# An up projection fed with the un-normed layer: the norm's weight and bias as two more columns, mean and deviation put in after the matmuls

**Trace summary.** One profiled execution on the slowest core, in us unless ns is written; L12 is line 12 of the kernel. 1 busy time (PEld: TensorE's weight loads), 2 busy tenths in 40 slices (PEclk: granted clock), 3 DMA queues, 4 the chain that ended last, 5 costly groups with the idle time before them and its releaser, 6 DMA issues.

```text
span 945.5 us, 15667 instructions
## 1 busy us (share of the span) xinstructions
PE 888.7 (94%) x6415; PEld 847.5 (90%) x6415; DVE 550.9 (58%) x898; ACT 446.6 (47%) x741; POOL 93.6 (10%) x171
## 2 busy tenths in 40 slices
PE   6989899989989998899999999999996999999995
PEld 5979899989989998889999899989985999999994
DVE  4785615553652554477666767666657666643444
ACT  4772725454272545454545444534433755533342
POOL 1041101000110100100000000000024000000033
PEclk9999979998998999799999999999997999999998
DMA  8455314313332521334444343354541555555451
GB/s 285 137 198 185 111 53 154 103 50 117 129 95 72 155 79 48 105 102 138 129 128 129 126 125 119 127 190 120 172 134 45 179 164 171 161 174 159 154 157 50
DMA packets 34183, 123.57 MB, mean 131 GB/s; under 512 B 4224, under 2 KB 4368, under 8 KB 33856
## 3 DMA queue, kind: packets, MB, share of 16 engines
q1 hardware_dynamic: 30816, 110.67, 37.1%
q0 software_dynamic: 3104, 11.24, 3.5%
q10 hardware_dynamic: 192, 0.66, 0.2%
HBM read 118.52 MB, written 4.04 MB: 130 GB/s over the span
## 4 chain that ended last, share of the span: by engine, by line
PE 75%; DVE 9%; ACT 9%; issue 3%; DMA 3%; POOL 1%; SPq 0%; ACTq 0%; DVEq 0%; POOLq 0%
PE ps_acc L405 18%; PE ps_acc L407 18%; PE ps_acc L406 17%; PE ps_s L578 3%; ACT whi L846 2%; DMA wraw<-in_wst 2%; DVE cv L1262 2%; DVE wlo L1213 2%; ACT prob L965 1%; PE ps_s L512 1%; PE ps_ss L407 1%; PE ps_ss L406 1%; PE ps_ss L405 1%; PE ps_acc L502 1%; PE ps_row L690 1%
## 5 line engine op out<-in xcount | busy, mean ns | idle before, releaser
L1213 DVE TENSOR_TENSOR wlo<-wraw,whi 128x1024 fp32r<-128x1024 f32 x204 | 249.4, 1225 | 217.6 <-ACT whi L846 216.9
L846 ACT CAST whi<-wraw 128x1024 fp32r<-128x1024 f32 x204 | 212.8, 1044 | 125.7 <-DMA wraw<-in_wst 125.7
L405 PE MATMUL ps_acc<-xh,whi 128*128 128x288 f32 x576 | 184.7, 321 | 9.0 <-DVE wlo L1213 8.6
L407 PE MATMUL ps_acc<-xh,wlo 128*128 128x288 f32 x576 | 176.5, 306 | 0.0
L406 PE MATMUL ps_acc<-xl,whi 128*128 128x288 f32 x576 | 175.1, 304 | 0.0
L405 PEld LDWEIGHTS ps_acc<-xh,whi 128*128 128x128 f32 x576 | 115.1, 200 | 12.1 <-DVE wlo L1213 8.6
L406 PEld LDWEIGHTS ps_acc<-xl,whi 128*128 128x128 f32 x576 | 116.2, 202 | 0.7
L407 PEld LDWEIGHTS ps_acc<-xh,wlo 128*128 128x128 f32 x576 | 114.5, 199 | 0.0
L405 PE MATMUL ps_acc<-h_h,whi 128*128 128x288 f32 x256 | 77.2, 301 | 5.9 <-DVE h_l L1663 5.8
L1262 DVE SCALAR_TENSOR_TENSOR cv<-xp,vec,cv 128x292 f32<-128x292 f32 x96 | 50.4, 525 | 49.0 <-ACT cv L911 46.6
L407 PE MATMUL ps_acc<-h_h,wlo 128*128 128x288 f32 x256 | 77.1, 301 | 0.0
(11 more groups left out here) (355 smaller groups left out, 1950.6 us busy)
## 6 DMA issues: line engine op xcount, KB each, us to landing
wraw<-in_wst SPq DMA_DIRECT2D x204, 512.0 KB, 3.6
side<-in_ukT POOLq DMA_DIRECT2D x16, 256.0 KB, 4.0
out_ssm<-s_out POOLq DMA_DIRECT2D x8, 256.0 KB, 2.5
x<-in_xT SPq DMA_DIRECT2D x2, 576.0 KB, 5.9
ax<-in_xT POOLq DMA_DIRECT2D x1, 1152.0 KB, 6.6
out_y<-d SPq DMA_DIRECT2D x4, 288.0 KB, 2.1
ckvT<-in_cacheT POOLq DMA_DIRECT2D x1, 1024.0 KB, 7.6
ckvK<-in_cacheK POOLq DMA_DIRECT2D x1, 1024.0 KB, 10.5
```

The costliest lines, as they stand in the source:

```text
L405: pe.matmul(out, w, mh, start=first, stop=False)
L407: return pe.matmul(out, wl, mh, start=False, stop=last)
L846: act.copy(whi[:, s % RING, :], wraw[:, s % RING, :]).then_inc(split_hi, 1)
L1213: tt(wlo[:, s % RING, :], wraw[:, s % RING, :], whi[:, s % RING, :].bitcast(F32), ALU.subtract).then_inc(split_lo, 1)
```

**Old kernel.**

- measured time, median of 3: 948.23 us (944.94 to 2227.36)
- profiled execution: time, and span of its trace: 947.66 us, 945.5 us
- granted TensorE clock, mean over the span: 0.962
- busy: TensorE, weight loads: 888.7 us (94%), 847.5 us (90%)
- busy: VectorE, ScalarE, GpSimd: 550.9 us (58%), 446.6 us (47%), 93.6 us (10%)
- chain that ended last: TensorE, VectorE, ScalarE: 75%, 9%, 9% of the span

**Computes.**

```python
def _layernorm(t, g, b):
    tf = t.astype(jnp.float32)
    mu = jnp.mean(tf, axis=-1, keepdims=True)
    var = jnp.mean(jnp.square(tf - mu), axis=-1, keepdims=True)
    return ((tf - mu) * lax.rsqrt(var + LN_EPS)).astype(t.dtype) * g + b
...
    mix = (g_ssm * y_ssm + g_mla * y_mla) @ lp['w_out']
    h = _layernorm(ALPHA * x + mix, lp['ln1_g'], lp['ln1_b'])
    ff = jnp.square(jax.nn.relu(h @ lp['w_up'])) @ lp['w_down']
    y = _layernorm(ALPHA * h + ff, lp['ln2_g'], lp['ln2_b'])
```

**Modification.** The up projection now reads `e_h` and `e_l`, the split of `d1 * ln1_g`, where `d1` is the layer before its mean is taken off and before it is divided by the deviation. Two columns are added to the 288: `ln1_g` and `ln1_b`, so that each chunk also yields the product of the weights with them. Behind the matmuls VectorE copies the bias column to `wb`, adds minus the mean times the weight column (`lnt` 3), and multiplies with the reciprocal of the deviation (`lnt` 5); ScalarE adds the bias within the relu, squares, and rounds to the high part. The residual, the normed `d1`, is formed in the down projection instead of the up projection. The first partial mean is taken from the first block rather than from four, and the sums over the features stand within the first chunk of `u` (`last_sums`). In the second layer norm the first partial mean and the squares are moved likewise.

```diff
+E = T + 2
...
+            def up(b, first=False):
+
+
                 wait_split(("u", b))
-            out = [open_turn(("u", b)) for b in range(2)]
-            for k in range(KB):
-                pe.wait_ge(h_lo, k + 1)
-                for b in range(2):
-                    mm = passes(out[b][:, 0:T], *part(("u", b), k), h_h[:, k, :], h_l[:, k, :], k == 0, k == 7)
-                    if k == 7:
-                        mm.then_inc(chunk_used, 1)
-            for b in range(2, FB):
-                dense(("u", b), open_turn(("u", b)), lambda k: (h_h[:, k, :], h_l[:, k, :]))
+                out = open_turn(("u", b))
+                for k in range(KB):
+                    if first:
+                        pe.wait_ge(e_lo, k + 1)
+                    mm = passes(out[:, 0:E], *part(("u", b), k), e_h[:, k, :], e_l[:, k, :], k == 0, k == 7)
+                    if first and k == 4:
+                        last_sums(0, d1, sq1)
+                mm.then_inc(chunk_used, 1)
+
+            pe.wait_ge(gb_lo, 2)
+            up(0, True)
+            for b in range(1, FB):
+                up(b)
...
+            def last_sums(n, d, sq):
+
                 wait_evac(pe, ("d", 7, 0) if n else ("o", 7))
+                pe.wait_ge(ln_run, 11 * n + 10)
+                pe.matmul(ps_s[:, 0:T], ones, lnt[:, n, 1, :], start=True, stop=False)
                 pe.matmul(ps_s[:, 0:T], ones, d[:, 7, :], start=False, stop=True).then_inc(ln_pe, 1)
+                pe.wait_ge(ln_run, 11 * n + 11)
+                pe.matmul(ps_ss[:, 0:T], ones, lnt[:, n, 2, :], start=True, stop=False)
                 pe.wait_ge(ln_sq, 8 * n + 8)
                 pe.matmul(ps_ss[:, 0:T], ones, sq[:, 7, :], start=False, stop=True).then_inc(ln_pe, 1)
...
+            def e_high(b):
+                act.activation(e_h[:, b, 0:T], d1[:, b, :], ACT.Identity, scale=v1(V_LN1G + b)).then_inc(e_hi, 1)
...
+                if b == 1:
+                    act.wait_ge(s_stored[0], 16 * GROUPS // 2)
+                    act.wait_ge(s_stored[1], 16 * GROUPS // 2)
+                    act.copy(e_h[:, :, T:T + 1], v1(V_LN1G, KB).unsqueeze(2)).then_inc(gb_hi, 1)
+                    act.copy(e_h[:, :, T + 1:E], v1(V_LN1B, KB).unsqueeze(2)).then_inc(gb_hi, 1)
+                if b >= 2:
+                    ln_square(0, d1, sq1, b - 2)
+                    e_high(b - 2)
+            ln_square(0, d1, sq1, 6)
+            e_high(6)
+            ln_square(0, d1, sq1, 7)
+            e_high(7)
+
+            def activate(b):
+
+                act.wait_ge(u_scaled, b + 1)
+                act.wait_ge(wb_done, b + 1)
+                act.activation(rl[:, b % 2, :], rl[:, b % 2, :], ACT.Relu, bias=wb[:, b % 2:b % 2 + 1]).then_inc(rl_done, 1)
+                act.wait_ge(rl_done, b + 1)
+                if b >= 2:
+                    act.wait_ge(ff_lo, b - 1)
+                act.activation(ff[:, b % 2, :], rl[:, b % 2, :], ACT.Square).then_inc(ff_sq, 1)
                 act.wait_ge(ff_sq, b + 1)
                 act.copy(ff_h[:, b, :], ff[:, b % 2, :]).then_inc(ff_hi, 1)
 
             for b in range(FB):
                 ahead(("u", b))
-                wait_used(act, ("u", b))
-                if b >= 2:
-                    act.wait_ge(ff_sq, b - 1)
-                act.activation(rl[:, b % 2, :], acc_of(("u", b))[:, 0:T], ACT.Relu).then_inc(acc_sem(("u", b)), 1)
-                if b:
-                    ff_high(b - 1)
-                if b < KB:
-                    act.wait_ge(setup_done, 2)
-                    act.wait_ge(h_lo, b + 1)
-                    act.activation(d1[:, b, :], d1[:, b, :], ACT.Identity, scale=ALPHA,
-                                   bias=lnb[:, b:b + 1]).then_inc(ah_done, 1)
-            ff_high(FB - 1)
+                if b == 0:
+                    ln_root(0)
+                activate(b)
...
+            def inverse(n):
                 dve.wait_ge(ln_std, n + 1)
-                dve.reciprocal(lnt[:, 6, :], lnt[:, 5, :]).then_inc(ln_step, 1)
-                dve.wait_ge(ln_step, 5 * n + 5)
...
-            def scaled(n, d, b, col):
-                if b >= 2:
-                    dve.wait_ge(ln_w, 6 * n + b - 1)
-                stt(d[:, b, :], d[:, b, :], v1(col + b), lnt[:, 6, :], ALU.mult, ALU.mult).then_inc(ln_z, 1)
-
-            def h_low(b):
-                dve.wait_ge(h_hi, b + 1)
-                stt(h_l[:, b, :], d1[:, b, :], v1(V_LN1B + b), h_h[:, b, :].bitcast(F32), ALU.add,
-                    ALU.subtract).then_inc(h_lo, 1)
+                dve.reciprocal(lnt[:, n, 5, :], lnt[:, n, 4, :]).then_inc(ln_step, 1)
+                dve.wait_ge(ln_step, 4 * n + 4)
+
+            def e_low(b):
+                dve.wait_ge(e_hi, b + 1)
+                stt(e_l[:, b, 0:T], d1[:, b, :], v1(V_LN1G + b), e_h[:, b, 0:T].bitcast(F32), ALU.mult,
+                    ALU.subtract).then_inc(e_lo, 1)
...
                 block_sum(0, ax, d1, b - 1)
+                if b >= 3:
+                    e_low(b - 3)
             block_sum(0, ax, d1, KB - 1)
-            moments(0, d1)
-            scaled(0, d1, 0, V_LN1G)
-            for b in range(1, KB):
-                scaled(0, d1, b, V_LN1G)
-                h_low(b - 1)
-            h_low(KB - 1)
+            for b in range(5, KB):
+                e_low(b)
+
+            def placed(b):
+
+                key = ("u", b)
+                wait_used(dve, key)
+                if b >= 2:
+                    dve.wait_ge(ff_hi, b - 1)
+                acc = acc_of(key)
+                dve.tensor_copy(wb[:, b % 2:b % 2 + 1], acc[:, T + 1:E]).then_inc(wb_done, 1)
+                stt(ff_t[:, b % 2, :], lnt[:, 0, 3, :], acc[:, T:T + 1], acc[:, 0:T], ALU.mult, ALU.add
+                    ).then_inc(acc_sem(key), 1)
+                wait_evac(dve, key)
+                tt(rl[:, b % 2, :], ff_t[:, b % 2, :], lnt[:, 0, 5, :], ALU.mult).then_inc(u_scaled, 1)
 
             def ff_low(b):
                 dve.wait_ge(ff_hi, b + 1)
                 tt(ff_l[:, b, :], ff[:, b % 2, :], ff_h[:, b, :].bitcast(F32), ALU.subtract).then_inc(ff_lo, 1)
 
             for b in range(FB):
-                key = ("u", b)
-                ahead(key)
-                wait_evac(dve, key)
-                if b >= 2:
-                    dve.wait_ge(ff_lo, b - 1)
-                tt(ff[:, b % 2, :], rl[:, b % 2, :], rl[:, b % 2, :], ALU.mult).then_inc(ff_sq, 1)
+                ahead(("u", b))
+                if b == 0:
+                    variance(0)
+                    inverse(0)
+                placed(b)
                 if b:
                     ff_low(b - 1)
             ff_low(FB - 1)
 
+            def residual(b):
+                tt(d1[:, b, :], d1[:, b, :], lnt[:, 0, 3, :], ALU.add).then_inc(ah_w, 1)
+                dve.wait_ge(ah_w, b + 1)
+                stt(d1[:, b, :], d1[:, b, :], v1(V_LN1G + b), lnt[:, 0, 5, :], ALU.mult, ALU.mult).then_inc(ah_z, 1)
+
             for b in range(KB):
                 for k in range(4):
                     ahead(("d", b, k))
-                    if b and k == 0:
-                        dve.wait_ge(ah_done, b)
-                        block_sum(1, d1, d2, b - 1)
-                    if b == 4 and k == 1:
```

More of the change, by code:

```diff
@@ L269, in layer_program @@
         mix_l = after("mix_l", [P, KB, T], F32R)
-        h_h = at("h_h", [P, KB, T], Z_XH, F32R)
-        h_l = after("h_l", [P, KB, T], F32R)
         ax = at("ax", [P, KB, T], Z_O)
@@ L277, in layer_program @@
         ff_l = at("ff_l", [P, FB, T], Z_A, F32R)
-        sq = after("sq", [P, KB, T])
-        lnt = after("lnt", [P, 7, T])
+        e_h = after("e_h", [P, KB, E], F32R)
+        e_l = after("e_l", [P, KB, E], F32R)
+        lnt = after("lnt", [P, 2, 6, T])
         lxb = after("lxb", [P, 2, T])
@@ L282, in layer_program @@
         rl = after("rl", [P, 2, T])
+        ff_t = after("ff_t", [P, 2, T])
         lnb = after("lnb", [P, KB])
+        wb = after("wb", [P, 2])
+        sq1 = at("sq1", [P, KB, T], Z_A)
+        sq2 = at("sq2", [P, KB, T], Z_XH)
         def psum(name, shape):
@@ L342, in layer_program @@
             "mix_g", "mix_t", "mix_hi", "mix_lo", "ax_in", "ax_done")
-        ln_run, ln_sq, ln_pe, ln_d, ln_cm, ln_xb, ln_step, ln_std, ln_w, ln_z, h_hi, h_lo, ah_done = sems(
-            "ln_run", "ln_sq", "ln_pe", "ln_d", "ln_cm", "ln_xb", "ln_step", "ln_std", "ln_w", "ln_z", "h_hi", "h_lo",
-            "ah_done")
+        ln_run, ln_sq, ln_pe, ln_first, ln_cm, ln_xb, ln_step, ln_std, ln_w0, ln_w, ln_z = sems(
+            "ln_run", "ln_sq", "ln_pe", "ln_first", "ln_cm", "ln_xb", "ln_step", "ln_std", "ln_w0", "ln_w", "ln_z")
+        gb_hi, gb_lo, e_hi, e_lo, u_moved, u_scaled, wb_done, rl_done, ah_w, ah_z, ah_done = sems(
+            "gb_hi", "gb_lo", "e_hi", "e_lo", "u_moved", "u_scaled", "wb_done", "rl_done", "ah_w", "ah_z", "ah_done")
         ff_sq, ff_hi, ff_lo, y_ready, y_out = sems("ff_sq", "ff_hi", "ff_lo", "y_ready", "y_out")
@@ L784, in _, with first_sum @@
```

(213 more changed lines are left out.)

**Outcome.** Run time went up by 4.1%.

The changed kernel takes 983.53 us as a median of four runs (982.19 to 984.18). The kernel before, run beside it, takes 947.35 us. The ratio, formed from the fast executions alone (one of the four of the kernel before took 2227.36 us and still counts in its median), is 1.0407, with a 95% interval of 1.0386 to 1.0429. By the medians the changed kernel is 36 us slower. The profiled execution took 982.19 us, with a span of 980.4 us.

A forecast was written before the change was run, and what follows sets the result against it. The prediction took a closed VectorE-ScalarE loop, 4.8 us a chunk against TensorE's 3.15, to bound the up projection: about 50 us lost minus 10 us at the entry, 40 us net, so 988 us, 80% between 970 and 1010.

The forecast's parts named there:

- The length of the ring: Up projection: one turn of waits between VectorE and ScalarE per weight chunk, put at 4.8 us against TensorE's 3.15 us.
- the allowance: Within each up-projection turn: 0.35 us, an estimate, for six hand-offs, the one-column copy and the bias.
- overlaps, which the prediction had ruled out: Up projection: the prediction held that nothing in the loop between VectorE and ScalarE overlaps, so durations add to 4.45 us.
- The cost: Up projection: thirty turns, each 1.65 us longer than before, about 50 us lost.
- The entry: Start of the up projection, where TensorE stood still: taking the normalisation off it was to give 10 us back.
- The two columns: Up projection: two more columns on 768 matmuls, at about 131/288 ns per column, cost 0.7 us in all.
- TensorE might lose clock while idle a third of the time: Up projection: TensorE idle a third of the time may lose its clock now and then, adding some us.
- The way to the other side: Up projection: the loop overlaps after all, TensorE stays the limit, only the entry's gain is left: 938 us; no separate chance.

**Why the prediction was right.**

The main cause of the loss is a ring of waits that the change closes between VectorE and ScalarE in the up projection. Both work their instructions off in order. In each turn VectorE splits off a weight chunk's low part, then places mean and deviation in the finished chunk; ScalarE then does relu, square and cast of that chunk, and only then the next high part, for which VectorE's next low part waits. The turn takes 4.72 us in the trace, against 3.18 us that TensorE needs for the 24 matmuls of a chunk. Moving ScalarE's relu, square and cast one turn later, with every operation kept (the kernel with the later turn, in what follows), brought 983.53 us to 937.97 us: the ring costs 45.6 us. What is left of it behind the gain at the entry is the loss: 36 us against the 947.35 us measured beside the change, 38 us against the 945.47 us that the kernel before took beside the experiments.

The Trainium skill's page "PSUM — Partial Sum Buffer" (Engine vs sequencer instructions) calls the queues of ScalarE and VectorE strictly first-in, first-out; the trace agrees: ScalarE stood idle 2.28 us in a turn before a relu that was not ready, while the split of the next weights stood behind it.

- The length of the ring was forecast as 4.8 us: 4.45 us from the durations of before (low part 1.225, two placing operations at 0.458, relu 0.412, square and cast 0.426 each, high part 1.049) and 0.35 us for hand-offs, the one-column copy and the bias. It is 4.72 us. The relu, which now adds a bias column and reads what VectorE wrote, takes 0.538 us, the first placing operation 0.509 us and the copy 0.151 us; together 0.33 us more than the rows of before gave, so the allowance was nearly all used by the operations. The trace of before held closer prices for two of them: ScalarE's residual there, which also reads SBUF and adds a bias column (L1186), took 537 ns, and VectorE's operation with a column as an operand (L1663) 506 ns at the median. The hand-offs, a few hundredths each, were more than paid back by overlaps, which the prediction had ruled out: the high part starts 0.09 us before the cast ends, and the copy and the first placing operation each start 0.08 us before the operation ahead of them ends. That the allowance came out so close is in part luck.
- The cost was forecast as 30 turns at 1.65 us, 50 us. With 3.18 us for TensorE's chunk, 30 x (4.72 - 3.18) is 46 us; the kernel with the later turn shows 45.6 us.
- The entry was to give back 10 us. In the kernel with the later turn, whose up projection is full, the stretch from the last matmul of the output projection to the first of the down projection is 106.5 us (713.1 to 819.6) against 115.9 us before (712.9 to 828.8), by the starts of both: 9.4 us, which already hold the price of the two columns. Both terms were somewhat too large, 50 against 45.6 us and 10 against 9.4 us, and in the difference, 40 us forecast, part of that cancels. At the end of the kernel 0.5 us are lost again: from the down projection's last matmul to the end of the span it is 14.1 us (922.6 to 936.7) instead of 13.6 us (931.9 to 945.5).
- The two columns were put at 0.7 us. From 305 to 302 matmuls in 40 us, a matmul goes from 131.1 to 132.5 ns, about 1 us on 768.
- That TensorE might lose clock while idle a third of the time did not happen: busy 29.89 of 40 us, so idle a quarter of them, and waiting up to 1.3 us at a time, it kept a granted clock of 1.00. Before the change its mean was 0.65 from 715 to 720 us, behind a wait of 1.9 us for the norm's sums, and 0.50 from 720 to 725 us, within a wait of 5.8 us.
- The way to the other side that was named, a ring that overlaps and leaves only the entry's gain, 938 us, is what the kernel with the later turn measured: 937.97 us. The change without the closed ring is a gain; the place of three instructions in ScalarE's order turned 7.5 us of gain (945.47 to 937.97 us) into 38 us of loss (945.47 to 983.53 us).

In the trace of the changed kernel TensorE waited 38.7 us in all for an accumulator that VectorE gives back, which suggests that two accumulators are too few. That rival was tried and fell: with four in place of two the kernel took 981.4 us, and TensorE waited 36.2 us for the low parts of the weights instead. Too much load on ScalarE fell as well: its square done twice cost 14.0 us in the changed kernel, where the ring is closed, and 0.8 us with the later turn, where it is open.

**What to carry to other kernels.**

When a chain of an epilogue crosses from one in-order engine to another and back, follow both programs once around: if, within one turn, each engine waits for a result that the other produces only later in that same turn, the period is close to the sum of all the durations, whatever the busy shares say (here 4.72 us of 4.8 us, with VectorE and ScalarE each busy about half of the time). Issue the crossing operations one turn later than their input, so that the loop closes over two turns. And when the engine that should be full waits, ask what its releaser itself waited for: here two more accumulators left the period at 4.71 us, and it showed up as another wait.

**What was not expected of the hardware and its profile.**

The chain of the changed kernel books 1.11 us of each turn to "issue", as in these lines (start us, length us, what):

```profile
784.86 1.06 ACT whi L857
...
785.94 0.04 DVE wlo L1234
785.98 1.11 issue
787.09 0.15 DVE wb L1703
```

In the timeline of the same trace VectorE's low part (L1234) starts at 785.94 us and runs for 1.23 us, in that very time. "Issue" here is work of the same engine ahead of the next link, not an empty engine, and 1.11 us of the 4.72 us would be missed if it were left out. The low part kept its 1225 ns, the same as before the change, and TensorE kept a granted clock of 1.00 with 29.89 of 40 us busy.
